# Whole query projections two pairs ahead, q1's weights in halves, and down projections one pair of ups later

**Trace summary.** How to read it: one execution, slowest core, us unless ns; L and a number is a source line. 1 busy time by engine, 2 the same in 40 slices (tenths; PEclk the granted TensorE clock), 3 DMA queues, 4 the chain that set the end, 5 groups by cost and what they waited for, 6 DMA issues and landing times.

```text
span 328.4 us, 5896 instructions; the slowest of 8 cores (326.1 to 328.4 us)
## 1 busy us (share of the span) xinstructions
PE 313.7 (96%) x2233; PEld 285.7 (87%) x2233; DVE 217.6 (66%) x398; ACT 181.3 (55%) x342; POOL 192.6 (59%) x100
## 2 busy tenths in 40 slices
PE   7979999999999999989999999999999999999992
PEld 7869888867999688979999999999999999999981
DVE  2676667756996755476555687678679668643465
ACT  4646886787531734885555555555555555556500
POOL 1035545323963251979997766766666666698800
PEclk9989999999999999999999999999999999999998
DMA  7998622302749069718675554555655655563003
GB/s 184 298 331 255 223 75 64 93 36 75 248 131 310 7 150 274 224 63 269 202 188 184 184 172 166 189 187 186 192 194 192 194 193 195 192 225 97 0 2 128
DMA packets 16188, 55.57 MB, mean 169 GB/s; under 512 B 1936, under 2 KB 2080, under 8 KB 16160
## 3 DMA queue, kind: packets, MB, share of 16 engines
q1 hardware_dynamic: 16160, 55.19, 53.0%
HBM read 54.13 MB, written 1.05 MB: 168 GB/s over the span
## 4 chain that ended last, share of the span: by engine, by line
PE 82%; ACT 5%; DMA 4%; DVE 4%; POOL 2%; issue 2%; SPq 1%; DVEq 1%; ACTq 0%
PE bank L301 25%; PE bank L303 24%; PE bank L302 24%; DMA raw<-w_q 4%; PE bank L374 2%; ACT prob L690 2%; PE bank L412 2%; PE bank L396 1%; SPq L272 1%; DVE w2l L855 1%; POOL w5l L1169 1%; POOL w3l L1169 1%; PE bank L531 1%; PE bank L495 1%; PE bank L420 1%
## 5 line engine op out<-in xcount | busy, mean ns | idle before, releaser
L821 ACT ACTIVATE tap<-bank,cols 128x256 f32<-128x256 f32 x44 | 24.9, 565 | 67.4 <-PE bank L303 67.4
L1169 POOL TENSOR_TENSOR w3l<-raw,w3h 128x1024 fp32r<-128x1024 f32 x14 | 35.5, 2539 | 37.8 <-ACT w3h L668 37.7
L1106 DVE SCALAR_TENSOR_TENSOR tap<-bank,cols,tap 128x256 f32<-128x256 f32 x44 | 21.2, 482 | 44.6 <-ACT tap L821 44.1
L1169 POOL TENSOR_TENSOR w0l<-raw,w0h 128x1024 fp32r<-128x1024 f32 x13 | 33.2, 2555 | 25.5 <-ACT w0h L668 25.5
L1169 POOL TENSOR_TENSOR w1l<-raw,w1h 128x1024 fp32r<-128x1024 f32 x14 | 41.0, 2930 | 4.5 <-ACT w1h L668 4.4
L1169 POOL TENSOR_TENSOR w4l<-raw,w4h 128x1024 fp32r<-128x1024 f32 x13 | 39.1, 3005 | 6.1 <-ACT w4h L668 6.1
L303 PE MATMUL bank<-x1h,w4l 128*128 128x258 f32 x88 | 25.0, 284 | 0.0
L301 PE MATMUL bank<-x1h,w4h 128*128 128x258 f32 x88 | 24.9, 282 | 0.0
L302 PE MATMUL bank<-x1l,w4h 128*128 128x258 f32 x88 | 24.8, 282 | 0.0
L855 DVE TENSOR_TENSOR w2l<-raw,w2h 128x1024 fp32r<-128x1024 f32 x10 | 24.2, 2423 | 0.0
L1108 DVE SCALAR_TENSOR_TENSOR bank<-bank,cols,tap 128x256 f32<-128x256 f32 x44 | 21.7, 493 | 3.3
(11 more groups left out here) (339 smaller groups left out, 1078.8 us busy)
## 6 DMA issues: line engine op xcount, KB each, us to landing
raw<-w_up SPq DMA_DIRECT2D x44, 512.0 KB, 5.1
raw<-w_down SPq DMA_DIRECT2D x22, 512.0 KB, 4.3
raw<-w_o SPq DMA_DIRECT2D x8, 512.0 KB, 3.4
raw<-w_gate SPq DMA_DIRECT2D x8, 512.0 KB, 5.8
raw<-w_q SPq DMA_DIRECT2D x7, 512.0 KB, 13.4
front<-first_in SPq DMA_DIRECT2D x8, 385.0 KB, 8.4
raw<-w_ple SPq DMA_DIRECT2D x2, 512.0 KB, 5.2
g_b<-ln_g SPq DMA_DIRECT2D x2, 512.0 KB, 6.8
```

What stands on the lines that cost most here:

```text
L821: sc.activation(tap[a][:, :], up_bank(kind, f)[:, HALO:NQ], ACT.Identity, scale=cols[:, c + 2:c + 3], bias=cols[:, c + 3:c + 4]).then_inc( ...
L1106: ve.scalar_tensor_tensor(tap[a][:, :], src[:, 1:1 + TOK], cols[:, c + 1:c + 2], tap[a][:, :], ALU.mult, ALU.add)
L1169: gp.tensor_tensor(w[1][:, :], raw[u % RAW][:, :], f32(w[0][:, :]), ALU.subtract).then_inc(w_lo_gp, 1)
```

**Starting point.**

| | before |
|---|---|
| time, median of 3 | 330.34 us (330.29 to 346.9) |
| time of the profiled execution, its span | 330.23 us, 328.4 us |
| TensorE / VectorE / ScalarE / GpSimd busy | 313.7 / 217.6 / 181.3 / 192.6 us |
| granted clock, 12:18 / 18:24 / 24:30 / 30:36 us | 1.00 / 0.83 / 0.88 / 1.00 |
| TensorE busy in 12:18 / 18:24 / 24:30 / 30:36 | 5.43 / 3.85 / 6.00 / 5.48 us |
| TensorE busy in 60:70 / 70:80 / 130:150 | 10.00 / 8.82 / 18.87 us |
| distance of 258-column products from 31.54 us on | 0.12 us |
| scores of pairs 0, 1, 2, 3, 6 start on TensorE | 24.45, 30.15, 37.22, 43.47, 62.17 us |
| down 0 starts, up 2 behind it | 145.69, 148.5 us |

**Task.**

```python
# layer 0 of: sliding-window attention with sinks -> LN1 -> gated ConvFFN + gated embedding -> LN2
qkv = x @ w_qkv + b_qkv                       # 16 query heads, 2 key/value heads of 64
scores = einsum("bnqkgd,bnskd->bkgnqs", q, kb) * HD ** -0.5      # window 128
logits = where(valid, scores - slopes * dist, -inf)
m = maximum(max(logits), sink); pexp = exp(logits - m)
probs = pexp / (sum(pexp) + exp(sink - m))
x = layer_norm(ALPHA * x + (probs @ v) @ w_o, ln1_g, ln1_b)
ple = (p @ ple_w) * sigmoid(x @ ple_gate_w + ple_gate_b)
h = conv(x @ w_up)                            # causal, depthwise, width 3; D_FF = 2816
ffn = (gelu(h[:, :FF]) * h[:, FF:]) @ w_down
out = layer_norm(ALPHA * x + ffn + ple, ln2_g, ln2_b)
```

**Patch.** Query projections 1 to 7 are issued whole: q1 ahead of all scores, projection j+2 behind the scores of pair j. q1's weights come in two loads of 512 columns, each with its own high and low part; its low part moves from GpSimd to VectorE. q2's low part is made in two pieces. ScalarE makes q3's high part ahead of the value copies and all later ones one place sooner. The product of bias and scale (bqs) moves from VectorE to GpSimd. In the first projections the last block now goes by terms as the others do. In the FFN, down f stands behind ups f+2 instead of f+1, with its weights one place later in ORDER and its low part one block later on VectorE.

```diff
--- before.py
+++ after.py
@@ -41,10 +41,12 @@
 
 
 LATE = 4
+BEHIND = 2
 ORDER = ([("k", 0), ("q", 0), ("v", 0)] + [("q", j) for j in range(1, PAIRS)] + [("p", 0)]
          + [("o", n) for n in range(KT)] + [("p", 1)] + [("g", k) for k in range(KT)] + [("ug", 0), ("uu", 0)]
-         + [u for f in range(1, NF - LATE + 1) for u in (("ug", f), ("uu", f), ("d", f - 1))]
-         + [u for f in range(NF - LATE + 1, NF) for u in (("ug", f), ("uu", f))] + [("d", f) for f in range(NF - LATE, NF)])
+         + [("ug", 1), ("uu", 1)]
+         + [u for f in range(BEHIND, NF - LATE + BEHIND) for u in (("ug", f), ("uu", f), ("d", f - BEHIND))]
+         + [u for f in range(NF - LATE + BEHIND, NF) for u in (("ug", f), ("uu", f))] + [("d", f) for f in range(NF - LATE, NF)])
 UNIT = {name: u for u, name in enumerate(ORDER)}
 EARLY = 3
 FIRST_W = EARLY * P
@@ -83,7 +85,7 @@
 def low_on_vector(u):
 
     kind, i = ORDER[u]
-    return (kind == "d" and i < NF - LATE) or (kind in ("o", "g") and i % 2 == 1) or (kind, i) == ("ug", 0)
+    return (kind == "d" and i < NF - LATE) or (kind in ("o", "g") and i % 2 == 1) or (kind, i) in (("q", 1), ("ug", 0))
 
 
 def lows_before(u, vector):
@@ -182,12 +184,15 @@
         raw_in = [sem(f"raw_in{i}") for i in range(RAW)]
         first_in_ok = [sem(f"first_in_ok{i}") for i in range(KT)]
         wf_hi, wf_lo = sem("wf_hi"), sem("wf_lo")
+        q1_in, q1_hi, q1_lo = [sem("q1_in0"), sem("q1_in1")], sem("q1_hi"), sem("q1_lo")
+        q2_lo = sem("q2_lo")
         cols_in, table_in, sinks_in, hal_in, p_in = (sem("cols_in"), sem("table_in"), sem("sinks_in"), sem("hal_in"),
                                                  sem("p_in"))
         rows1_in, rows2_in = sem("rows1_in"), sem("rows2_in")
         w_hi, w_lo_gp, w_lo_ve, w_used = sem("w_hi"), sem("w_lo_gp"), sem("w_lo_ve"), sem("w_used")
         const_ok, ident_ok, ones_ok = sem("const_ok"), sem("ident_ok"), sem("ones_ok")
         x_hi, x_lo, p_hi, p_lo = sem("x_hi"), sem("x_lo"), sem("p_hi"), sem("p_lo")
+        bqs_ok = sem("bqs_ok")
         k_sum, k_hi, k_lo = sem("k_sum"), sem("k_hi"), sem("k_lo")
         v_sum, v_turned, v_ok = sem("v_sum"), sem("v_turned"), sem("v_ok")
         q_sum, q_hi, q_lo = sem("q_sum"), sem("q_hi"), sem("q_lo")
@@ -271,7 +276,9 @@
             for k in range(KT):
                 sp.dma_start(front[:, k, :], first_in[k, :, 0:FIRST_W + NK]).then_inc(first_in_ok[k], 16)
             sp.dma_start(cols[:, :], columns[:, :]).then_inc(cols_in, 16)
-            load(3)
+            for i in range(2):
+                s = slice(i * HALF, (i + 1) * HALF)
+                sp.dma_start(raw[UNIT["q", 1]][:, s], weights["q"](1)[:, s]).then_inc(q1_in[i], 16)
             sp.dma_start(table[:, :], tables[:, :]).then_inc(table_in, 16)
             sp.dma_start(sink_b[:, :, :].rearrange("p a j -> p (a j)"), sinks[0, :].partition_broadcast(P)).then_inc(sinks_in, 16)
             sp.dma_start(hal[0:HR, :], halo_tables[:, :]).then_inc(hal_in, 16)
@@ -322,18 +329,12 @@
                     return pe.matmul(o, wf[:, u, i, k, :], xs[e][:, k, since:NK], start=(k, n) == (0, 0),
                                      stop=(k, n) == (KT - 1, 2), skip_group_check=True)
 
-                if k < KT - 1:
-                    for n in range(3):
-                        wait_term(n)
-                        for part in parts:
-                            product(*part, n)
-                    return
                 for n in range(3):
                     wait_term(n)
-                for part in parts:
-                    for n in range(3):
+                    for part in parts:
                         last = product(*part, n)
-                    last.then_inc(w_used, 1)
+                        if (k, n) == (KT - 1, 2):
+                            last.then_inc(w_used, 1)
 
             def stationary(u, o, x, x_ready=None):
 
@@ -354,9 +355,11 @@
                 if first == 0:
                     if j >= 2:
                         pe.wait_ge(q_lo, j - 1)
-                    pe.wait_ge(*low_done(UNIT["q", j]))
+                    pe.wait_ge(*((q1_lo, 1) if j == 1 else (q2_lo, 1) if j == 2 else low_done(UNIT["q", j])))
                 x, w = tokens(xs, NK - NQ, NQ), split[UNIT["q", j] % SPLIT]
                 for k in range(first, end):
+                    if j in (1, 2) and k == KT // 2:
+                        pe.wait_ge(*low_done(UNIT["q", j]))
                     last = mm3(q_bank(j)[:, 0:NQ], [blocks(w[i])[:, k, :] for i in range(2)], [x[i](k) for i in range(2)],
                                k == 0, k == KT - 1)
                 if end == KT:
@@ -564,8 +567,8 @@
 
             def down(f):
                 pe.wait_ge(*low_done(UNIT["d", f]))
-                if added_by(f):
-                    pe.wait_ge(resid_in, added_by(f))
+                if added_by(f + 1):
+                    pe.wait_ge(resid_in, added_by(f + 1))
                 pe.wait_ge(act_lo, f + 1)
                 for b in range(TB):
                     for half in range(2):
@@ -598,15 +601,14 @@
             keep_warm(WARM_START)
             for k in range(KT):
                 project_first(k)
-            project_q(1, 0, KT // 2)
+            project_q(1, 0, KT)
 
             for j in range(PAIRS - 1):
                 scores(j)
                 if j == 0:
                     turn_v()
-                project_q(j + 1, KT // 2, KT)
                 if j + 2 < PAIRS:
-                    project_q(j + 2, 0, KT // 2)
+                    project_q(j + 2, 0, KT)
                 else:
                     for k in range(2):
                         embed(0, 0, k)
@@ -657,8 +659,8 @@
             for f in range(NF):
                 up("ug", f)
                 up("uu", f)
-                if 1 <= f <= NF - LATE:
-                    down(f - 1)
+                if BEHIND <= f < NF - LATE + BEHIND:
+                    down(f - BEHIND)
             down_last()
 
 
@@ -669,7 +671,7 @@
 
             def high(kind, i):
                 u = UNIT[kind, i]
-                sc.wait_ge(raw_in[u % RAW], 16 * (u // RAW + (u % RAW >= EARLY)))
+                sc.wait_ge(raw_in[u % RAW], 16 * (u // RAW + (u % RAW > EARLY)))
                 if u >= SPLIT:
                     sc.wait_ge(w_used, u - SPLIT + 1)
                 copy(split[u % SPLIT][0][:, :], raw[u % RAW][:, :]).then_inc(w_hi, 1)
@@ -678,6 +680,12 @@
                 sc.wait_ge(first_in_ok[k], 16)
                 copy(xh[:, k, :], x_raw[:, k, :]).then_inc(x_hi, 1)
                 copy(wf[:, :, 0, k, :], front[:, k, 0:FIRST_W].rearrange("p (u m) -> p u m", u=EARLY)).then_inc(wf_hi, 1)
+
+            def first_q_high(i):
+
+                sc.wait_ge(q1_in[i], 16)
+                u, s = UNIT["q", 1], slice(i * HALF, (i + 1) * HALF)
+                copy(split[u][0][:, s], raw[u][:, s]).then_inc(w_hi if i else q1_hi, 1)
 
             def q_high(j):
                 sc.wait_ge(q_sum, j + 1)
@@ -733,11 +741,13 @@
             sc.activation(hesink[0:HR, :], ones[0:HR, 0:KV], ACT.Exp)
             for k in range(KT):
                 first_high(k)
-            high("q", 1)
+            first_q_high(0)
+            first_q_high(1)
             sc.wait_ge(k_sum, 1)
             copy(ks[0][:, :], bank[B_K][:, 0:NK]).then_inc(k_hi, 1)
             q_high(0)
             high("q", 2)
+            high("q", 3)
             sc.wait_ge(v_turned, 1)
             copy(v[:, :, :].rearrange("p t d -> p (t d)"), bank[B_VT][:, 0:HALF - P])
             copy(v_first[0:HALO, :], bank[B_VT][0:HALO, HALF - P:HALF]).then_inc(v_ok, 1)
@@ -755,12 +765,12 @@
                     halo_exps()
                     prob_out(PAIRS - 1)
                 exp_sink(j)
-                if j + 3 < PAIRS:
-                    high("q", j + 3)
-                elif j + 3 == PAIRS:
+                if j + 4 < PAIRS:
+                    high("q", j + 4)
+                elif j + 4 == PAIRS:
                     high("p", 0)
                 else:
-                    high("o", j + 2 - PAIRS)
+                    high("o", j + 3 - PAIRS)
                 if j == 1:
                     sc.wait_ge(p_in, 16)
                     copy(ps_[0][:, :, :], p_raw[:, :, :]).then_inc(p_hi, 1)
@@ -773,7 +783,7 @@
             rden_out(PAIRS - 1)
             o_high(PAIRS - 1)
             ple_out(0, 1)
-            for n in range(2, KT):
+            for n in range(3, KT):
                 high("o", n)
             high("p", 1)
             for k in range(3):
@@ -861,6 +871,13 @@
                 ve.tensor_tensor(wf[:, :, 1, k, :], front[:, k, 0:FIRST_W].rearrange("p (u m) -> p u m", u=EARLY),
                                  f32(wf[:, :, 0, k, :]), ALU.subtract).then_inc(wf_lo, 1)
 
+            def first_q_low(i):
+
+                u, s = UNIT["q", 1], slice(i * HALF, (i + 1) * HALF)
+                ve.wait_ge(w_hi if i else q1_hi, 1)
```

(29 more changed lines are left out.)

**Predicted.** The prediction took TensorE to bound the kernel, busy 313.7 of 328.4 us. Gains of 3.4 us at the start and 1.1 us in the down part sum to 4.5: 330.3 - 4.5 = 325.8 us, range 323.9 to 328.6.

**After the run.** Run time went down by 0.58%.

| | before | changed |
|---|---|---|
| median of 20 executions of each | 337.32 us | 329.6 us |
| fastest of them | 329.74 us | 326.64 us |
| ratio of the comparison, 95% interval | 1 | 0.9942 [0.9917, 0.9967] |
| profiled execution, slowest core | 328.4 us | 325.4 us |
| the core in the middle of the eight | 327.2 us | 324.9 us |

The comparison leaves out disturbed executions, in which the cores of a die run slower throughout whatever the kernel and of which both kernels had many, so the ratio and not the medians is to be read: 0.58% or 1.9 us faster, where 4.5 us had been forecast. The profile alone would say more, 3.0 us.

What follows compares the result with a forecast made beforehand.

Steps and rivals of the forecast that it cites:

- the start: Attention's beginning, up to the third scores: q1's low part in halves was to gain 3.4 us.
- the down part: FFN: placing down 0 behind the third ups was to remove TensorE's 1.1 us wait for its low half.
- the mechanism of the start: First projections: halves end TensorE's 2.2 us wait for q1's low half and slow products behind it costing 1.6 us.
- 3.4 us up to the third scores: Attention's beginning: third scores start near 33.8 instead of 37.2 us, despite one more half projection before them.
- 2.2 + 1.6 + 0.5 us: Attention's beginning: wait for q1's low half, loss to slow products, and wait for q3's low half.
- an expected wait: Attention's beginning: TensorE was expected to wait about 0.35 us for q2's first half.
- the added products: Before the third scores: one more half projection, 12 products, 1.44 us, missing later behind the seventh scores.
- VectorE would have caught up: FFN: with down 0's low half behind the second ups, VectorE is no longer late; 1.1 us gained.
- nothing is won or lost behind the seventh scores: Attention's tail, 63.12 to 78.06 us: VectorE and ScalarE set the chain, so 1.44 us less TensorE work gives nothing back.
- the clock in that stretch: Between 62 and 78 us: idle TensorE's clock falls, 6 us more, ending at 332 us; slower by over 2% 0.02.

**Why the prediction missed its size, and what was right in it.**

The main cause of the measured outcome: the change won about 3 us, as the profile without a fallen clock shows (325.4 in place of 328.4 us in the slowest core), and lost 1.8 us of it again in more than half of its executions, because it left TensorE more idle in the attention's last pair, where the clock then fell to 1.2 GHz in one to three of the eight cores. Over three runs of the changed kernel, 11 of 19 undisturbed executions had such a core (its mean granted clock is 0.985, where the others have 0.992 and above) and took 329.0 us in the median; the 8 others took 327.2. With 1.4 us of repeated products put into TensorE's idle time there, no core of 48 in six executions lost its clock and the kernel took 326.9 us, a ratio of 0.9904 where the change alone had 0.9942; on the same chip the change alone had such cores in both of its undisturbed executions, at 328.8 and 329.1 us. Of the 2.6 us that are missing against the forecast of 4.5, the clock is about 1.0 on average (1.8 us in 11 of 19 executions, an estimate), the start 0.8 and the down part 0.5 to 0.8.

**Right: the mechanism of the start.** The forecast held that q1's weights in halves would end TensorE's 2.2 us wait and with it the slow products behind. The wait fell to 0.4 us in the slowest core and was 0 to 1.0 us over the eight, and the granted clock is 1.00 from 18 to 30 us in all eight cores. Before it was 0.83 from 18 to 24 in the slowest core, and the clock had fallen in three of the eight cores only. Since the slowest core sets the time, its removal counts fully: cores 0, 3 and 5, which had lost it, took 327.7 to 328.4 us, the five others 326.1 to 327.2. The bias product's 2.21 us on VectorE stood beside a GpSimd piece of 2.34 us, began 0.16 us behind it and ended with it; both read their inputs from the on-chip memory SBUF. Moved to GpSimd the product took 0.21 us. This agrees with the Trainium skill, "SBUF — State Buffer", section "Who interferes with whom": a VectorE instruction with two inputs in SBUF contends with a GpSimd instruction that reads there, and whichever came first blocks the other.

**Mis-sized: 3.4 us up to the third scores.** It was 2.6 us (37.15 to 34.53 by the timeline of the slowest core of each profile; 35.6 to 33.9 in the middle of the eight cores). The forecast's own terms do not give its 3.4 us: 2.2 + 1.6 + 0.5 us won, less 0.35 us for an expected wait (which did not come in the slowest core) and 1.44 us for the added products, is 2.5. The rest came from placing the third scores at 33.8 us, for which no row was given. In the traces of the two slowest cores q1's products began 2.65 us earlier (1.7 us by the shorter wait, 0.9 because the first projections ended earlier), the stretch from there to the second scores grew by 0.8 us, and the one to the third shrank by 0.8. The forecast left out what delayed the second scores: ScalarE takes q3's high part ahead of the value copies and the first exponentials, and q3's weights land late, so that ScalarE stood 1.94 us for them until 23.96. From the first to the second scores it was 6.11 us in that core and 5.26 in the quickest of the eight. With q3's weights loaded earlier ScalarE's wait was at most 0.38 us, and this distance 5.3 to 6.0 us over eight cores, where the changed kernel had 5.3 to 7.4 over 24. So the late weights cost the slow cores most, and 0.2 us in the middle.

**Mis-sized: 1.1 us for the down part.** It gave 0.3 to 0.6 us. The sum took it that VectorE would have caught up; but ScalarE's gelu and high parts come late in the first two blocks, so VectorE starts down 0's low half at 144.80 and takes 3.29 us for it, and TensorE still waits 0.6 us. With the down part undone the wait was 1.1 us again.

**Right, with a limit: nothing is won or lost behind the seventh scores.** The forecast said that 1.44 us less for TensorE there give nothing back, as VectorE and ScalarE set that stretch. It was 15.96 us before and 15.90 after from the seventh scores to the output projection. With the second half of the last projection put back behind the seventh scores, these came 1.4 us earlier, yet only 0.4 us reached the output projection, since the loop through ScalarE and VectorE then limits the pair before: VectorE read the scores 2.1 us after they began (1.0 in the changed kernel), and from there on the way was 14.8 us long, against 14.9 with less for TensorE to do.

**The step that failed: the clock in that stretch was treated as a remote case.** The forecast named it, at 332 us and with the whole way to the slower side at 2%, and left it out of the sum. It needed no such extreme to matter. The emptiest 4 us of TensorE in this part held 3.16 us of work before and 2.57 after, with waits of 0.3 to 0.8 us. The traces caught six cores with the fall (five of the changed kernel, one of the kernel with the half projection put back): in each the clock was at the lower level for 6.8 us, beginning between 70.7 and 72.4 us. One such core lost 2.4 us, not 6. With eight cores, 12% of them (18 of 152) were enough to spoil 58% of the executions. The profile on which the forecast rested, and the first one of the changed kernel, have none of them.

The Trainium skill, "TensorE: Matmul & The Clock Gate", section "What's actually happening", puts it so that "the default state is throttled, and activity releases the throttle", depending on how busy the engine has been recently. The traces agree as far as they go: where TensorE's emptiest 4 us held 2.57 us of work, 18 of 152 cores lost their clock, and where they held 3.50 none of 48. But the busy share does not decide it alone: in the 24 traced cores of the changed kernel it is the same 2.56 to 2.58 us, and five of them fell. Of a kernel's start the section says that the number of slow matmuls differs between runs of one kernel; here what differed from one execution to the next was whether a core's clock fell at 71 or 72 us.

What stays open: the kernel before also had 5 cores of 152 with a mean clock of 0.983 to 0.988 in its undisturbed executions, all of them on the chip on which the repeated products were tried (5 of 48 there), and no trace shows where those lost it. Why a core keeps its clock in one execution and loses it in the next, at the same busy share, was not tried, nor were fewer repeated products. And that no core falls with them rests on six executions.

**What to carry to other kernels.**

Work taken from a full engine is not free where it had filled the engine's idle time: look at TensorE's busy share in the stretch that loses the work, compared with the same work before and not with the same microseconds. Here it dropped from 3.16 to 2.57 of 4 us, and the clock fell in some cores of more than half of the executions. Judge such a change by all cores of many executions, not by one profile; the slowest of eight turns a 12% event into one that hits every second execution. Where the chain runs through other engines, a few repeated products in TensorE's waits can be the cheapest repair: here they took no time on the chain and brought the ratio from 0.9942 to 0.9904.

**What the runs showed of the hardware that was not expected.**

The clock fell without any long wait: ahead of it stood four waits of 0.3 to 0.8 us within 4.6 us, and most cores with the same four waits kept their clock. At the start of the kernel before, the three cores that lost it had stood 1.85, 2.15 and 2.46 us in one wait, for q1's low half. The fall lasted 6.8 us in the last pair's part and 3.4 us at the start. And an instruction of 8 columns took 2.21 us on VectorE beside a GpSimd piece, and 0.21 us on GpSimd.
